# A decoder block on eight cores: per-half waits ahead of the output and down projections, and the exponents' products in another PSUM bank

## The chip, the cores and the metric

The kernel runs on the 8 cores of one Trainium2 chip. Each core computes 1024 tokens (one half of one of the 4 sequences) through the whole layer, with no traffic between cores; a core that has the second half of a sequence recomputes what it needs of the first. The metric is the device time in microseconds (us) of the slowest core.

## What is computed

The reference is one decoder layer, cut here to what matters:

```
u = rmsnorm(h);  proj = u @ w_in              # q k v z xBC dt gate_a gate_s
out_a = attention(rope(q), rope(k), v, sinks) @ w_attn_br
xbc   = silu(causal_conv(xBC, 4 taps))        # x, B, C of the SSD branch
a     = dt * a_neg;  a_cs = cumsum(a) per chunk of 128 tokens
decay = exp(a_cs[l] - a_cs[s]), masked        # "exponents" below
out_s = rmsnorm(ssd(x, B, C, decay) * silu(z)) @ w_ssd_br
merged = sigmoid(gate_a) * out_a + sigmoid(gate_s) * out_s
h += merged @ w_o
h += (silu(f @ w_gate) * (f @ w_up)) @ w_down # f = rmsnorm(h), FFN_HIDDEN = 5632
h += sigmoid(rmsnorm(h) @ w_pg) * (p @ w_pp);  return rmsnorm(h)
```

## The kernel before

Activations lie transposed: 16 blocks of 128 features on the partitions, 1024 tokens in the free dimension. A product of TensorE (PE) covers one half of the tokens, MW = 512 columns, so each block of output features has two units, tg = 0 and tg = 1. A unit of a full projection is 16 matmuls of 128x128 by 512 columns (`proj`, matmul at L601), and it fills one PSUM bank.

PSUM has eight banks of 512 float32 words. A `Banks` object is a ring over some of them: `claim` gives the next bank and, if the ring has gone round, makes PE wait until the evacuation of the unit that held it; `filled(key)` and `freed(key)` are the semaphore values that say so. Every engine's order of work is written out by hand. From the merge stage on, all projections go through one ring `acc` of four banks, so PE can be four units ahead of VectorE (DVE).

The stages that the change touches, in order of time:

- **Convolution and attention stage, ending at 590 us.** The list `TICKS` gives PE's units one by one; a unit of the convolution takes 16 matmuls (`early_proj`, L609). Beside them, at fixed ticks, run the score products (`scores`, L698 and L702, two-bank tile `pair`), the turned probabilities (`probs_turned`, L712), the value products (`values`, L724) and the turned outputs (`outputs_turned`, L732). The small products of this stage share a ring `paux` of two banks (6 and 7). At four ticks, three apart, `exponents` (L741) multiplies the values a by a triangle to give running sums; its bank comes from `paux` too, and DVE empties it in `exponent_split` (L1474 to L1476 read or follow it, L1481 writes the last part), ScalarE (ACT) then writes `exponent_rows` (L1144, L1145). POOL prepares the operand in `rows_of_a` (L1778). Bank 3 is held by the ring `stb`, the prefix states, which are complete before the first of the exponents. On ACT the order in a tick is evacuation (L1088), first tap (L1094), tanh (L1101), then the exponentials of the scores (`exps`, L1110); on DVE exponent_split, the attention's small steps, then the taps (L1413) and the silu (L1433).
- **Merge stage, 778 to 1169 us.** For each of 8 column pairs pc: gate_a, attention branch, gate_s, SSD branch, each with 2 blocks x 2 halves. DVE multiplies the last branch out of PSUM (L1651) and adds into MG (L1653), which raises `s_mg` by one per block and half, 32 in all.
- **Output projection, from 1171 us.** Ahead of it stands `barrier(e, "pe", 2)`: PE drains, signals its end of stage, and waits until all four engines have ended theirs. The other engines have the same barrier. SyncE (SP) waits for the four ends and loads the residual H, 16 blocks of 512 KB, over memory that the merge stage used. DVE adds each unit to H in `add_block` (L1660).
- **Feed-forward.** The 44 blocks of hidden features come in six groups, the first of 4 blocks and five of 8 (`FGROUPS`). A group has its gate and up projections (L601), in pairs of blocks; DVE multiplies each up unit into ACTT (L1698), which raises `s_acc_dve`. Then the group's part of the down projection: 16 output blocks by two halves, each unit `gch` (4 or 8) matmuls (L985) over the group's blocks of ACTT. Ahead of every chunk of down weights PE waits for the last up unit of the group, that of tg = 1. The last group runs all of tg = 0 first and then tg = 1.

The weights are streamed by POOL's DMA queue (L1737) into four buffers of one chunk each; each waits until PE has used the chunk that held the buffer.

Of the kernel before, what the change touches and what calls it, by code (L numbers as in the profile page):

```python
# [147 lines left out]
def build(NT):  # L148
    TK = NT * 128
    MW = min(512, TK)  # L150
    NG = TK // MW
# [30 lines left out]
    with st:  # L182
# [176 lines left out]
        s_paux = sem("early_aux_full")  # L359
# [39 lines left out]
        s_conv = sem("conv_taps")  # L399
        s_th = sem("conv_tanh")  # L400
        s_silu = sem("conv_silu")
        s_arep = sem("exponent_a_by_row")
        s_spl = sem("exponent_split")
        s_lr = sem("exponent_rows")
# [50 lines left out]
        pacc = Banks(pb[0:3], s_pacc, {"act": s_pacc_act, "dve": s_pacc_dve})  # L455
        stb = Banks(pb[3:4], s_st, {"dve": s_st_dve})
        trb = Banks(pb[3:6], s_tr, {"act": s_tr_act, "dve": s_tr_dve})
        prb = Banks([pair], s_pair, {"act": s_pair_act})
        paux = Banks(pb[6:8], s_paux, {"act": s_paux_act, "dve": s_paux_dve})
        xb = Banks(pb[0:1], s_x, {"dve": s_x_dve})  # L460
# [98 lines left out]
        with nc.Block() as block:  # L559
# [3 lines left out]
            def _(e):  # L563
# [172 lines left out]
                def exponents(i):  # L736

                    e.wait_ge(s_arep, i + 1)
                    bk = claim(paux, ("lr", i), "dve")
                    for c in range(4):  # L740
                        ins = e.matmul(out=bk[:, c * 128:(c + 1) * 128], lhsT=arep[:, c, :], rhs=C("tri"), start=True, stop=True)  # L741
                    ins.then_inc(s_paux, 1)

                def x_tokens(n):

# [142 lines left out]
                        outputs_turned(AT_TICK[t])  # L888
                e.drain().then_inc(s_end["pe"], 1)
                e.wait_ge(s_st_dve, stb.given["dve"])  # L890
                z_tokens(0)
                e.wait_ge(s_pacc_act, pacc.given["act"])
                e.wait_ge(s_pacc_dve, pacc.given["dve"])
# [31 lines left out]
                for pc in range(8):  # L925
                    for what, name, off, nk, src, by in (("ga", "w_in", OFF_GA, KC, UT, "act"), ("ab", "w_attn_br", 0, 8, attnT, "dve"),
# [12 lines left out]
                                    elif (cb, tg) == (1, 1):  # L939
                                        rstd_spread()  # L940
                        end_chunk(ci)
                barrier(e, "pe", 2)
                for pc in range(8):
                    wo, ci = chunk(("wo", pc), "w_o", 0, KC, pc * 256, (pc + 1) * 256)
                    for cb in range(2):
                        for tg in range(NG):
                            proj(("wo", pc * 2 + cb, tg), "dve", wo, cb, KC, MG, tg)
                    end_chunk(ci)

# [11 lines left out]
                for gi, (ch0, gch) in enumerate(FGROUPS):  # L961
                    ring = (gi % 2) * 8
                    for pp in range(gch // 2):
                        c0 = (ch0 + pp * 2) * 128
                        for what, name in (("gate", "w_gate"), ("up", "w_up")):
                            w, ci = chunk((what, gi, pp), name, 0, KC, c0, c0 + 256)
                            for cb in range(2):
                                for tg in range(NG):
                                    if gi == 0 and pp == 0 and what == "gate" and cb == 0:
                                        e.wait_ge(s_hu, NU - NG + tg + 1)  # L970
                                    proj((what, gi, pp, cb, tg), "act" if what == "gate" else "dve", w, cb, KC, UT, tg)
                                    if gi == 0 and pp == 0 and what == "gate" and cb == 0:
                                        hsum(0, tg)
                            end_chunk(ci)
                    wdn = {}
                    for tgs in ([(0, 1)] if gi < GL else [(0,), (1,)]):
                        for cp in range(4):
                            if cp not in wdn:
                                wdn[cp] = chunk(("down", gi, cp), "w_down", ch0, ch0 + gch, cp * 512, (cp + 1) * 512)
                            e.wait_ge(s_acc_dve, acc.freed(("up", gi, gch // 2 - 1, 1, NG - 1)))  # L980
                            for cb in range(4):
                                for tg in tgs:
                                    bk = claim(acc, ("down", gi, cp * 4 + cb, tg), "dve")
                                    for k in range(gch):
                                        ins = e.matmul(out=bk[:, 0:MW], lhsT=wdn[cp][0][:, k, cb * 128:(cb + 1) * 128], rhs=ACTT[:, ring + k, tg * MW:(tg + 1) * MW],  # L985
                                                       start=(k == 0), stop=(k == gch - 1))
                                    ins.then_inc(s_acc, 1)
                                    if gi == GL and tg == 1 and cp * 4 + cb == 3:
                                        hsum(1, 0)
                            end_chunk(wdn[cp][1])  # L990
# [350 lines left out]
            def _(e):  # L1341
# [127 lines left out]
                def exponent_split(i):  # L1469

                    key = ("lr", i)
                    ps = paux.bank(key)
                    e.wait_ge(s_paux, paux.filled(key))
                    chain(e.tensor_copy(out=sp1, in_=ps))  # L1474
                    chain(e.scalar_tensor_tensor(out=spx, in0=sp1, scalar=C("rows", 0, 1), in1=ps, op0=ALU.mult, op1=ALU.add))
                    step_free = e.tensor_copy(out=sp2, in_=spx)  # L1476
                    step_free.then_inc(s_paux_dve, 1)
                    e.wait_ge(s_paux_dve, paux.freed(key))
                    if i >= 1:
                        e.wait_ge(s_lr, i)  # L1480
                    e.scalar_tensor_tensor(out=sp3, in0=sp2, scalar=C("rows", 1, 2), in1=spx, op0=ALU.mult, op1=ALU.add).then_inc(s_spl, 1)  # L1481
# [246 lines left out]
            def _(e):  # L1728
# [42 lines left out]
                def rows_of_a(i):  # L1771

                    hf, c0 = i // 2, i % 2 * 4
                    e.wait_ge(s_dt1, 4 + 2)
                    if i >= 1:
                        e.wait_ge(s_paux, paux.filled(("lr", i - 1)))
                    for c in range(4):
                        ins = e.tensor_copy(out=arep[:, c, :].rearrange("p (j s i) -> p j s i", j=4, s=8),  # L1778
                                            in_=bc(dtv_m[:, 1, c0 + c, hf * 16:(hf + 1) * 16].rearrange("p (j i) -> p j i", j=4).unsqueeze(2), [128, 4, 8, 4]))
                    ins.then_inc(s_arep, 1)  # L1780
# [8 lines left out]
                for t in range(NTK):  # L1789
                    what, a, b = TICKS[t]  # L1790
                    if t == 4:
                        e.wait_ge(s_xl[5 % NX], 32)
                        send()
                    if t == 9:
                        e.wait_ge(s_xl[8 % NX], 32)
                        send()
                    if t >= 10:
                        early_weights(t)
                    if open_rope is not None:
                        rw, rb, rt = open_rope  # L1800
                        ts = slice(0, 128) if rw == "kp" else slice(128 + rt * MW, 128 + (rt + 1) * MW)
                        rope_sum(open_rope, QT[:, rb, rt * MW:(rt + 1) * MW] if rw == "q" else KT[:, rb, ts])
                    open_rope = (what, a, b) if what in ("q", "k", "kp") else None
                    if t + 1 in LR_TICK:
                        rows_of_a(LR_TICK[t + 1])
                    if t in RQ_TICK:
                        e.wait_ge(s_lr, 4)
                        e.wait_ge(s_paux, paux.filled(("lr", 3)))
                        e.wait_ge(s_dt1, 4 + 4)
                        e.wait_ge(s_dt2, 4 + 6)  # L1810
                        row_heads(0, RQ_TICK[t])
                    if what == "x":
                        tag, blk = CONVB[a]
                        if b == 0:
                            if a == 0:
                                e.wait_ge(s_u, NJ)
                                e.wait_ge(s_pool, 1)
                            if blk >= 20:
                                e.wait_ge(s_pacc_act, pacc.freed(("h", blk)))
                            elif tag == "m":  # L1820
                                e.wait_ge(s_halo, 1 + [q for q in range(NPB) if CONVB[q][1] == blk][0])
                            if a >= NB:
                                e.wait_ge(s_silu, a - NB + 1)
                            e.tensor_copy(out=pre[a % NB][:, 0:3], in_=halo[:, blk, 0:3]).then_inc(s_head, 1)
                        elif tag == "p":
                            e.wait_ge(s_head, a + 1)
                            e.wait_ge(s_pacc_act, pacc.freed(("x", a, b)))
                            e.tensor_copy(out=halo[:, blk, 0:3], in_=pre[a % NB][:, TK:TK + 3]).then_inc(s_halo, 1)
# [235 lines left out]
```

## Time and profile before

| | |
|---|---|
| median of 3 runs | 2356.91 us (2355.7 to 2482.35) |
| the profiled execution | 2354.59 us, its span on the slowest core (core 5) 2353.0 us |
| spans of cores 0 to 7 | 2350.4, 2346.0, 2349.9, 2348.1, 2351.1, 2353.0, 2349.0, 2350.5 us |
| PE busy | 2249.0 us, 96% of the span |
| DVE, ACT, POOL busy | 44%, 28%, 24% |
| DMA | 82 GB/s on the mean |

PE is the engine that the others wait for from 590 us on. A matmul's busy time is a latency, and matmuls overlap, so times between starts say more than the busy share. The median of the unprofiled runs is 2.3 us above the profiled execution.

### The profile page before, as it was taken

What the parts mean: (1) busy time and instruction counts of PE and PEld (TensorE: products, weight loads), DVE (VectorE), ACT (ScalarE), POOL (GpSimd) and SP (SyncE); (2) the same over time, 40 slices, a digit from 0 to 9 for tenths busy, and PEclk for the clock granted to TensorE, in tenths of its full rate; (3) what the DMA queues carried; (4) which work ended last, traced back from release to release, by engine and by line L of the source; (5) the groups of instructions that cost most, each with busy time, mean ns of one, the idle gap of its engine ahead of it and who ended that gap; (6) DMA issues with size and microseconds to landing.
All of it is one profiled execution on the core that took longest, in us unless ns stands there. A gap on an engine that the chain in (4) does not pass through costs nothing.

```text
span 2353.0 us, 33972 instructions; the slowest of 8 cores (2346.0 to 2353.0 us)
## 1 busy us (share of the span) xinstructions
PE 2249.0 (96%) x12110; PEld 1067.3 (45%) x12110; DVE 1029.7 (44%) x1558; ACT 655.5 (28%) x1122; POOL 570.8 (24%) x630
## 2 busy tenths in 40 slices
PE   4899899989999999999999999999999999999996
PEld 2454445444455444444444444444444444444442
DVE  4457788788898321111133332322322322324535
ACT  3446555666677301010012000000000000002433
POOL 0130000010686311111133222022021021124665
PEclk8999999999999999999999999999999999999998
DMA  9634242433123444434394273433344333464503
GB/s 247 168 70 69 39 64 47 73 51 58 28 51 60 70 76 79 82 71 80 70 222 85 41 130 72 85 75 73 72 82 80 72 72 75 76 119 72 90 10 134
DMA packets 33939, 193.64 MB, mean 82 GB/s; under 512 B 3696, under 2 KB 5104, under 8 KB 13680
## 3 DMA queue, kind: packets, MB, share of 16 engines
q0 software_dynamic: 23360, 154.94, 37.4%
q1 hardware_dynamic: 10416, 36.54, 4.7%
q8 instruction: 102, 1.67, 0.3%
q14 instruction: 61, 0.50, 0.1%
HBM read 338.00 MB, written 8.39 MB: 147 GB/s over the span
## 4 chain that ended last, share of the span: by engine, by line
PE 86%; DVE 5%; ACT 3%; issue 3%; DMA 1%; POOL 1%; DVEq 0%; SPq 0%; ACTq 0%; POOLq 0%
PE pb L601 52%; PE pb L985 13%; PE pb L609 13%; PE pb L778 2%; DVE arena L1413 1%; ACT arena L1110 1%; DMA arena<-xr 1%; DVE arena L1505 1%; PE pb L646 1%; PE pair L698 1%; DVE arena L1521 1%; PE pb L1008 1%; DVE arena L1433 0%; PE pair L702 0%; PE pb L712 0%
## 5 line engine op out<-in xcount | busy, mean ns | idle before, releaser
L601 PE MATMUL pb<-arena 128*128 128x512 bf16 x5632 | 1224.4, 379 | 3.2 <-DVEq L552 2.2
L601 PEld LDWEIGHTS pb<-arena 128*128 128x128 bf16 x5632 | 551.3, 98 | 670.3 <-issue 8.9
L609 PE MATMUL pb<-arena 128*128 128x512 bf16 (+1 forms) x1760 | 397.8, 381 | 0.0
L985 PE MATMUL pb<-arena 128*128 128x512 bf16 x1408 | 305.0, 379 | 6.7 <-DVE arena L1698 6.7
L1311 ACT ACTIVATE arena<-pb 128x512 f32<-128x512 f32 x88 | 52.3, 597 | 787.6 <-DVE pb L1677 787.6
L609 PEld LDWEIGHTS pb<-arena 128*128 128x128 bf16 x1760 | 167.3, 99 | 193.3 <-issue 14.1
L1660 DVE TENSOR_TENSOR arena<-pb,arena 128x512 f32<-128x512 f32 x224 | 154.7, 690 | 228.5 <-PE pb L985 152.3
L985 PEld LDWEIGHTS pb<-arena 128*128 128x128 bf16 x1408 | 137.4, 98 | 174.6 <-issue 10.1
L1677 DVE TENSOR_TENSOR pb<-pb,arena 128x512 f32<-128x512 f32 x120 | 83.8, 699 | 284.6 <-PE pb L601 270.1
L1413 DVE SCALAR_TENSOR_TENSOR arena<-arena 128x1024 f32<-128x1024 f32 x132 | 172.2, 1304 | 27.6 <-ACT arena L1094 18.1
L1698 DVE TENSOR_TENSOR arena<-pb,arena 128x512 bf16<-128x512 f32 x88 | 60.9, 692 | 244.4 <-PE pb L601 244.4
L1927 POOL TENSOR_TENSOR arena<-arena 128x512 f32<-128x512 f32 x88 | 111.0, 1262 | 231.6 <-ACT arena L1311 231.6
L1910 POOL TENSOR_TENSOR arena<-arena 128x512 f32<-128x512 f32 x88 | 111.4, 1266 | 78.9 <-ACT arena L1286 78.0
L1270 ACT ACTIVATE arena<-pb 128x512 f32<-128x512 f32 x64 | 38.2, 597 | 327.3 <-PE pb L601 327.3
L778 PE MATMUL pb<-arena 128*128 128x512 bf16 x512 | 115.7, 379 | 1.1 <-issue 0.5
L1286 ACT ACTIVATE arena<-arena 128x512 f32<-128x512 f32 x96 | 60.2, 628 | 159.0 <-DVE arena L1660 158.8
L1651 DVE TENSOR_TENSOR arena<-pb,arena 128x512 f32<-128x512 f32 x32 | 22.1, 692 | 179.8 <-PE pb L601 179.8
L1737 POOL DMA_DIRECT2D arena<-w_in x52 | 28.8, 555 | 266.3 <-PE pb L609 121.1
L1088 ACT ACTIVATE arena<-pb 128x512 f32<-128x512 f32 x88 | 52.8, 600 | 138.0 <-PE pb L609 138.0
L1644 DVE TENSOR_TENSOR arena<-pb,arena 128x512 f32<-128x512 f32 x32 | 22.1, 691 | 133.5 <-PE pb L601 133.5
L778 PEld LDWEIGHTS pb<-arena 128*128 128x128 bf16 x512 | 48.3, 98 | 55.3 <-issue 2.2
L1737 POOL DMA_DIRECT2D arena<-w_up x22 | 11.7, 532 | 227.5 <-PE pb L985 119.0
(219 smaller groups left out, 1909.1 us busy)
## 6 DMA issues: line engine op xcount, KB each, us to landing
arena<-w_in POOLq DMA_DIRECT2D x52, 1024.0 KB, 10.0
arena<-w_gate POOLq DMA_DIRECT2D x22, 1024.0 KB, 8.9
arena<-w_up POOLq DMA_DIRECT2D x22, 1024.0 KB, 8.9
arena<-w_down POOLq DMA_DIRECT2D x20, 1024.0 KB, 8.8
arena<-xr SPq DMA_DIRECT2D x8, 1024.0 KB, 18.6
arena<-xpr SPq DMA_DIRECT2D x8, 1024.0 KB, 5.3
arena<-w_ssd_br POOLq DMA_DIRECT2D x8, 1024.0 KB, 9.4
arena<-w_o POOLq DMA_DIRECT2D x8, 1024.0 KB, 12.9
```

The source lines that it names most:

```text
L601: ins = e.matmul(out=bk[:, 0:MW], lhsT=wb[:, k, cb * 128:(cb + 1) * 128], rhs=src[:, k, tg * MW:(tg + 1) * MW], start=(k == 0), stop=(k == ...
L609: ins = e.matmul(out=bk[:, 0:b - a], lhsT=wb[:, k, cb * 128:(cb + 1) * 128], rhs=src[:, k, a:b], start=(k == 0), stop=(k == KC - 1))
L778: ins = e.matmul(out=bk, lhsT=UT[:, k, cs], rhs=w[:, k], start=(k == 0), stop=(k == KC - 1))
L985: ins = e.matmul(out=bk[:, 0:MW], lhsT=wdn[cp][0][:, k, cb * 128:(cb + 1) * 128], rhs=ACTT[:, ring + k, tg * MW:(tg + 1) * MW], start=(k = ...
L1088: e.activation(out=pre[n % NB][:, 3 + tg * MW:3 + (tg + 1) * MW], in_=pacc.bank(key)[:, 0:MW], func=AF.Copy).then_inc(s_pacc_act, 1)
L1286: e.activation(out=sq[i % 2], in_=H[:, m, tg * MW:(tg + 1) * MW], func=AF.Square, scale=D ** -0.5).then_inc(s_hq, 1)
L1413: ins = e.scalar_tensor_tensor(out=cacc[s], in0=pre[s][:, j:j + TK], scalar=C("convw", blk * 4 + j, blk * 4 + j + 1), in1=cacc[s], op0=ALU ...
L1660: e.tensor_tensor(out=hv, in0=acc.bank(key)[:, 0:MW], in1=hv, op=ALU.add).then_inc(s_acc_dve, 1)
L1677: e.tensor_tensor(out=bk, in0=bk, in1=rsH[:, tg, :], op=ALU.mult).then_inc(s_gn, 1)
L1698: e.tensor_tensor(out=ACTT[:, ring + pp * 2 + cb, tg * MW:(tg + 1) * MW], in0=acc.bank(key)[:, 0:MW], in1=sgf[cb][tg], op=ALU.mult).then_i ...
L1910: e.tensor_tensor(out=ssum[:, tg, :], in0=ssum[:, tg, :], in1=sq[i % 2], op=ALU.add).then_inc(s_hs, 1)
L1927: e.tensor_tensor(out=sgf[cb][tg], in0=sgf[cb][tg], in1=rsH[:, tg, :], op=ALU.mult).then_inc(s_sr, 1)
```

## The change

Three edits.

1. The products of `exponents` leave the ring `paux` for a new ring `lrb` of one bank, bank 3, with semaphores of its own (`s_lrp` full, `s_lrp_dve` free). The first of them waits for the last prefix state to be out of the bank. The engines that waited on `paux` for them (DVE in `exponent_split`, POOL in `rows_of_a` and ahead of the first `row_heads`) wait on the new semaphore. PE waits for the new ring to be free before z's first product, which takes bank 3 next.
2. Ahead of the output projection PE still drains and signals its end, but doesn't wait for the other engines; the first unit of each half waits until MG of that half is complete.
3. In the down projection the wait ahead of each chunk goes; the first unit of each half waits for the last up product of that half.

```
+        lrb = Banks(pb[3:4], s_lrp, {"dve": s_lrp_dve})
...
                 def exponents(i):
 
                     e.wait_ge(s_arep, i + 1)
-                    bk = claim(paux, ("lr", i), "dve")
+                    if i == 0:
+                        e.wait_ge(s_st_dve, stb.given["dve"])
+                    bk = claim(lrb, ("lr", i), "dve")
                     for c in range(4):
                         ins = e.matmul(out=bk[:, c * 128:(c + 1) * 128], lhsT=arep[:, c, :], rhs=C("tri"), start=True, stop=True)
-                    ins.then_inc(s_paux, 1)
+                    ins.then_inc(s_lrp, 1)
...
                 e.wait_ge(s_st_dve, stb.given["dve"])
+                e.wait_ge(s_lrp_dve, lrb.given["dve"])
                 z_tokens(0)
...
-                barrier(e, "pe", 2)
+                e.drain().then_inc(s_end["pe"], 1)
                 for pc in range(8):
                     wo, ci = chunk(("wo", pc), "w_o", 0, KC, pc * 256, (pc + 1) * 256)
                     for cb in range(2):
                         for tg in range(NG):
+                            if pc == 0 and cb == 0:
+                                e.wait_ge(s_mg, 8 * 2 * NG - NG + tg + 1)
                             proj(("wo", pc * 2 + cb, tg), "dve", wo, cb, KC, MG, tg)
...
-                            e.wait_ge(s_acc_dve, acc.freed(("up", gi, gch // 2 - 1, 1, NG - 1)))
                             for cb in range(4):
                                 for tg in tgs:
+                                    if cp == 0 and cb == 0:
+                                        e.wait_ge(s_acc_dve, acc.freed(("up", gi, gch // 2 - 1, 1, tg)))
                                     bk = claim(acc, ("down", gi, cp * 4 + cb, tg), "dve")
...
                 def exponent_split(i):
 
                     key = ("lr", i)
-                    ps = paux.bank(key)
-                    e.wait_ge(s_paux, paux.filled(key))
+                    ps = lrb.bank(key)
+                    e.wait_ge(s_lrp, lrb.filled(key))
...
-                    step_free.then_inc(s_paux_dve, 1)
-                    e.wait_ge(s_paux_dve, paux.freed(key))
+                    step_free.then_inc(s_lrp_dve, 1)
+                    e.wait_ge(s_lrp_dve, lrb.freed(key))
```

## Rows read from the trace of the kernel before

**Rows 1.** Busy time by stretch, core 5: PE, PEld, DVE, ACT, POOL; PEclk; DMA share; GB/s.
```profile
1300.00:2300.00 1000.00, 993.26 (x4593) 449.40 (x4592) 309.65 (x447) 108.08 (x175) 240.09 (x237) 1.00 0.42 77
```

**Rows 2.** Waits of PE, 770 to 2353 us: us in total, times, longest.
```profile
PE pb L985 <- DVE arena L1698: 6.7, 6, 1.1
PE pb L601 <- DVEq L552: 2.2, 1, 2.2
```

**Rows 3.** Timeline of PE at the first two down projections: start, duration, instruction, idle before.
```profile
1291.74 48.51 PE L601 MATMUL pb<-arena 128*128 128x512 bf16 x224
1341.37 27.79 PE L985 MATMUL pb<-arena 128*128 128x512 bf16 x128 [1.12 <-DVE arena L1698]
1369.00 110.67 PE L601 MATMUL pb<-arena 128*128 128x512 bf16 x512
1480.79 55.41 PE L985 MATMUL pb<-arena 128*128 128x512 bf16 x256 [1.12 <-DVE arena L1698]
```

**Rows 4.** Timeline of DVE around the first down projection.
```profile
1340.43 0.69 DVE L1698 TENSOR_TENSOR arena<-pb,arena 128x512 bf16<-128x512 f32 x1 [2.76 <-PE pb L601]
1343.37 0.69 DVE L1660 TENSOR_TENSOR arena<-pb,arena 128x512 f32<-128x512 f32 x1 [0.17 <-PE pb L985]
```

**Rows 5.** Timeline of all engines from the merge's end into the output projection.
```profile
1168.93 0.69 DVE L1651 TENSOR_TENSOR arena<-pb,arena 128x512 f32<-128x512 f32 x1 [1.97 <-PE pb L601]
1169.73 0.69 DVE L1653 TENSOR_TENSOR arena<-arena 128x512 bf16<-128x512 f32 x1
1170.93 115.81 PE L601 MATMUL pb<-arena 128*128 128x512 bf16 x528 [2.17 <-DVEq L552]
1176.58 0.69 DVE L1660 TENSOR_TENSOR arena<-pb,arena 128x512 f32<-128x512 f32 x1 [6.16 <-DMA arena<-xT]
```

**Rows 6.** Timeline of PE across its other drain, ahead of z's first product.
```profile
586.47 3.62 PE L609 MATMUL pb<-arena 128*128 128x512 bf16 x16
590.56 3.61 PE L778 MATMUL pb<-arena 128*128 128x512 bf16 x16 [0.47 <-issue]
```

**Rows 7.** Timeline of PE around the first two of the exponents.
```profile
461.12 1.13 PE L741 MATMUL pb<-arena 128*128 128x128 f32 x8 [1.43 <-ACT arena L1119]
471.71 0.59 PE L698 MATMUL pair<-arena 128*128 128x512 bf16 x2 [0.99 <-ACT arena L1110]
480.00 0.40 PE L724 MATMUL pb<-arena 128*128 128x65 bf16 x8 [1.89 <-DVE arena L1476]
484.00 0.59 PE L698 MATMUL pair<-arena 128*128 128x512 bf16 x2
```

**Rows 8.** Timelines of DVE and ACT in the same stretch.
```profile
457.69 4.07 DVE L1413 SCALAR_TENSOR_TENSOR arena<-arena 128x1024 f32<-128x1024 f32 x3 [0.31 <-ACT arena L1094]
462.82 0.68 DVE L1474 CAST arena<-pb 128x512 bf16<-128x512 f32 x1
477.77 0.69 DVE L1474 CAST arena<-pb 128x512 bf16<-128x512 f32 x1 [1.63 <-PE pb L741]
482.31 1.54 ACT L1110 ACTIVATE arena<-pair,arena 128x256 bf16<-128x256 f32 x4
```

**Rows 9.** Busy time by stretch, in turn of cores 5, 5, 7, 3 and 4.
```profile
45.00:59.00 14.00, 14.00 (x39) 6.83 (x37) 5.91 (x9) 0.39 (x1) 0.00 (x0) 0.51 0.85 211
...
1169.00:1176.00 7.00, 5.07 (x16) 2.02 (x17) 1.32 (x2) 0.00 (x0) 1.12 (x2) 0.76 0.41 108
...
1169.00:1176.00 7.00, 5.97 (x28) 2.77 (x29) 1.35 (x3) 0.15 (x1) 1.12 (x2) 1.00 0.55 150
...
240.00:262.00 22.00, 19.24 (x126) 9.45 (x124) 16.70 (x28) 10.00 (x16) 1.21 (x5) 1.00 0.30 49
...
240.00:262.00 22.00, 19.15 (x117) 9.28 (x118) 15.10 (x24) 10.97 (x18) 1.22 (x5) 0.92 0.27 49
```

**Rows 10.** Spans and mean granted clock by core, two of eight.
```profile
core 4: 2351.1 us, clock 0.989
core 5: 2353.0 us, clock 0.988
```

**Rows 11.** Timeline of PE at 250 us, core 4: a longer idle time.
```profile
250.86 0.40 PE L724 MATMUL pb<-arena 128*128 128x65 bf16 x8 [2.67 <-DVE arena L1600]
```

More of the change, by code:

```diff
@@ L401, in build @@
         s_silu = sem("conv_silu")
+        s_lrp = sem("exponent_cum_full")
+        s_lrp_dve = sem("exponent_cum_free")
         s_arep = sem("exponent_a_by_row")
@@ L1775, in rows_of_a @@
                     if i >= 1:
-                        e.wait_ge(s_paux, paux.filled(("lr", i - 1)))
+                        e.wait_ge(s_lrp, lrb.filled(("lr", i - 1)))
                     for c in range(4):
@@ L1807, in _ @@
                         e.wait_ge(s_lr, 4)
-                        e.wait_ge(s_paux, paux.filled(("lr", 3)))
+                        e.wait_ge(s_lrp, lrb.filled(("lr", 3)))
                         e.wait_ge(s_dt1, 4 + 4)
```

## The prediction

> **What bounds the kernel.** I went from the busy shares by stretch to PE's waits, and from there to the timelines where they stand. From 1300 to 2300 us PE is busy for 993.26 of 1000 us at a granted clock of 1.00 [rows 1]: matmuls are the bound, and only what PE waits for can be gained. From the merge stage to the end there is little of that, and the change aims at the two largest pieces: 6.7 us in six waits of the down projections for DVE's last up product, and 2.2 us in one wait of the output projection for the stage's end [rows 2]. The stretch before 590 us is another matter. There PE, ACT and DVE pass work round in a circle, and a wait of PE is worth something only where the circle goes through it.
>
> **Down projections.** The reader is to see two numbers in [rows 3]. 512 matmuls take 110.67 us, 0.216 us from start to start; and the second down projection starts 1480.79 − 1369.00 = 111.79 us after the gate's first matmul. Without a wait it would start 512 x 0.216 = 110.5 us after, so a wait costs 1.28 us. Its cause is that DVE takes the last up unit from 1340.43, for 0.69 us [rows 4]. After the change the first down unit reads tg = 0, whose up unit was filled 16 x 0.216 = 3.45 us earlier and is long out; the second unit needs tg = 1 and comes 8 x 0.216 = 1.73 us later, when the 1.28 us have passed. Five groups have 8 blocks: 5 x 1.28 = 6.4 us. The last of them runs all of tg = 0 first, which only adds room. The first group has 4 blocks, so its second unit comes after 0.86 us and still waits 0.42 us: gain 0.86. Together **−7.3 us**. Behind the new wait stand only PE's own units; DVE gets the first down unit earlier, and in the first group it keeps pace with a gap of 0.17 us between evacuations [rows 4], as before. Weight loads wait for PE's use of a buffer, so they move with PE. Bounds: 0 if the halves wait as long, 7.7 with all six whole.
>
> The Trainium skill, "Perfetto Trace Analysis", in its stages of a TensorE instruction, says that a matmul's reported end is an estimate from its size and not an observation. By the idle column, which counts from that end, the term would be 6.7 us instead of 7.3; the starts are what is observed here.
>
> **Output projection.** PE starts 2.17 us after its last matmul's end [rows 5]. Of this the drain stays. The other drain of PE, with a weight wait behind it, shows 0.47 us [rows 6]. MG of tg = 0 is complete one unit earlier; that of tg = 1 is finished at 1169.73 + 0.69 = 1170.42, while the second unit would come at about 1168.76 + 0.47 + 3.45 = 1172.7. So **−1.7 us**; bounds 0 and 2.3 (2.17 and the overlap of 0.16). Who is late next: DVE's first add waits for H until 1176.58 [rows 5]. SP's loads still wait for all four ends, so H doesn't come sooner, while PE's first unit is filled at 1172.7. PE has four banks, 13.8 us of work, and so would be stopped only after 1183. The cover is 5 us; were it gone, H's lateness would take this term back and no more.
>
> **The clock there.** On core 5, the slowest, the granted clock is 0.76 in the 7 us after this wait, on core 7 1.00 [rows 9]; the other six are at 1.00 as well. Core 5's 528 matmuls take 115.81 us against 114.1 at 0.216: the fall from 2.4 to 1.2 GHz costs it 1.7 us. With 0.5 us of idle time I expect no fall: **−1.7 us on core 5**. Core 4 is 1.9 us shorter [rows 10] and had none, so after the change the two are level, near 2342.2.
>
> **Exponents.** Removed from PE: 1.43 us ahead of the first product, 1.89 us of the value product behind the second [rows 7], the same again for the third and fourth, 6.6 us in all. I give it **0 us on the path**. First case: DVE has been busy without a gap since 457.69 and reaches the split at 462.82 on its own [rows 8]; PE's product 1.5 us earlier only lies longer. The next scores start at 471.71 when ACT lets them [rows 7]; PE waits 2.5 us there instead of 1.43 and 0.99. Second case: the exponents start behind scores that ACT releases, so DVE's split waits for them to 477.77 as before; the value product goes earlier, but the next scores start at 484.00, and ACT's exponentials that they need end at 482.31 + 1.54 = 483.85. The 1.89 us becomes 2.05 us in another place. The new one-bank ring is no bound: 477.77 comes 15 us after the previous split, and its copy out takes about 2 us. The wait for the prefix states and the new one before z are met long before. POOL waits for the same products under another name. Bounds: 0 and 6.6 us of gain; 0 because both next steps are released by ACT.
>
> **What these merged idle times may cost.** After 2.67 us of idle time [rows 11] the granted clock fell on five cores, as in core 4's 0.92, and not on three, as in core 3's 1.00 [rows 9]; after 2.17 to 2.27 us on one of eight; after 1.89 us on none. The two new ones of 2.5 us lie between, about even odds on each core, and those of 2.05 us near one in ten. What follows a fall here is on the path: the scores, a projection and the exponents that DVE waits for. A fall costs 1.7 us by the output projection's. With two places on each core and the slowest of four cores within 2 us counting, the likeliest is one fall on the slowest, sometimes two: **+2.2 us**; bounds 0 and 6.8 (all four places).
>
> **Sum.** −7.3 − 1.7 − 1.7 + 0 + 2.2 = −8.5 us against the profiled 2354.59 us: 2346.1. The median of the runs, 2356.91, stands 2.3 us above that execution, so 2348.4, and I say 2348. Own range: 2345 to 2351.
>
> **Rivals.**
> - *No fall on the slow cores.* −10.7 us, 2346. For it: even odds are a guess from eight cores. Chance 0.2.
> - *The exponents' waits were on the path.* If ACT's order shifts with them, 2.9 us (the first and third) to 6.6 us more: 2339 to 2343. Against it: ACT ends 0.15 us before the scores of 484.00. Chance 0.05.
> - *The wait stays.* The half's wait is met no sooner than the old one, or the drain holds PE for the 2.17 us, or H's loads hold the ring: the gain is 2 to 5 us, 2352 to 2355. Against it: 1.28 us against 1.73 of cover. Chance 0.13.
> - *Slower: a long fall.* At 45 to 59 us the granted clock is 0.51 for 14 us [rows 9], which costs 7 us of matmuls. If each new idle time of 2.5 us brought such a fall, two would cost 14 us against 10.7 gained: +3.3 us, 2360. It decides from 5.4 us for each of the two. Against it: the fall at 1171 cost 1.7. Chance 0.04.
> - *Waits of 1.1 us lower the clock too.* Then their removal gives back 6 x 1.7 = 10 us more: 2338. Against it: 1.00 over all of the down stages [rows 1]. Chance 0.02. The Trainium skill, "TensorE: Matmul & The Clock Gate", on a second failure mode, says that small idle times between groups, from cycling through PSUM banks, make the clock go down and up again; the trace speaks against it for waits of this size.
> - That the change doesn't do what it says has no room here: the edits name the two waits that the trace shows. It is in the third case.
>
> The forecast has the remaining 0.56.
>
> **Numbers.** Forecast and first rival lie in 2344 to 2351. With the persisting wait the range goes up to 2355, with part of the exponents' gain down to 2343. About 2% (47 us) is what a measurement of this kernel can tell from no change; no case reaches it: same 0.97, faster 0.02, slower 0.01.
>
> **What would show it.** Right: L985 without a wait for L1698 except some 0.4 us in the first group; L601 behind the drain after 0.5 us; scores at the same distances round the exponents, with idle times of 2.5 us and some falls of the clock there. Wrong: the stretch from 441 to 590 us shorter or longer by more than 3 us, or DVE adding later than the ring allows at 1183 us.

## The result, and the profile after

The changed kernel takes 2352.43 us (median of all 18 runs) against 2356.78 us of the kernel before (18 runs on the same chip). The ratio is 0.9979, with a 95% interval of 0.997 to 0.9987: 4.9 us less (0.0021 x 2356.8), with bounds of 3 and 7. The forecast was 2348, a gain of 8.5, in a range of 2343 to 2355. By the 2% that the prediction names this is no change, as it said. In some runs, and on cores 0 to 3 in the profiled execution of one experiment, halves_tail, the cores of a die had a lower clock; the ratios, the ranges of runs and every comparison below leave these out. The profiled execution took 2352.77 us, its slowest core is now core 2.

The page's first line and two of its groups, which answer to [rows 2]:

```profile
span 2351.2 us, 33955 instructions; the slowest of 8 cores (2344.6 to 2351.2 us)
...
L604 PE MATMUL pb<-arena 128*128 128x512 bf16 x5632 | 1222.7, 379 | 1.5 <-DVE arena L1520 1.0
...
L994 PE MATMUL pb<-arena 128*128 128x512 bf16 x1408 | 305.2, 379 | 0.3 <-DVE arena L1707 0.3
```

The down projections (now L994) wait 0.3 us in all instead of 6.7, and the full projections (now L604) no longer wait for the stage's end. What became of the waits before 590 us is in PE's waits, which for the exponentials (ACT) were 10.2 us in ten before and are 18.0 us in twelve now. First the kernel before (core 5), then the changed one (core 2):

```profile
PE pair L698 <- ACT arena L1110: 10.2, 10, 3.4
...
PE pair L701 <- ACT arena L1119: 18.0, 12, 3.4
```

The timeline of PE (core 2) at the output projection and the first two down projections, beside [rows 3, 5]:

```profile
1176.71 114.12 PE L604 MATMUL pb<-arena 128*128 128x512 bf16 x528 [0.48 <-issue]
...
1344.18 1.03 PE L994 MATMUL pb<-arena 128*128 128x512 bf16 x4
1345.50 26.92 PE L994 MATMUL pb<-arena 128*128 128x512 bf16 x124 [0.29 <-DVE arena L1707]
1372.26 110.67 PE L604 MATMUL pb<-arena 128*128 128x512 bf16 x512
1482.76 55.42 PE L994 MATMUL pb<-arena 128*128 128x512 bf16 x256
```

528 matmuls now take 114.12 us and not 115.81, so the clock doesn't fall there. The first unit of the first group (4 matmuls) goes ahead, the second waits shortly, and the second group starts 1482.76 − 1372.26 = 110.50 us after its gate instead of 111.79.

The timeline of PE round the exponents (now L746), core 2, beside [rows 7]:

```profile
461.97 1.05 PE L746 MATMUL pb<-arena 128*128 128x128 f32 x8
...
474.25 0.95 PE L701 MATMUL pair<-arena 128*128 128x512 bf16 x2 [2.76 <-ACT arena L1119]
...
476.50 4.24 PE L612 MATMUL pb<-arena 128*128 128x512 bf16 x16
480.58 1.05 PE L746 MATMUL pb<-arena 128*128 128x128 f32 x8
...
487.97 1.01 PE L701 MATMUL pair<-arena 128*128 128x512 bf16 x2 [2.19 <-ACT arena L1119]
...
510.25 0.59 PE L701 MATMUL pair<-arena 128*128 128x512 bf16 x2 [2.73 <-ACT arena L1119]
...
521.95 0.86 PE L701 MATMUL pair<-arena 128*128 128x512 bf16 x2 [2.19 <-ACT arena L1119]
```

No exponent waits for its bank, and the time is idle again ahead of the scores, in four pieces. After three of them the scores take 0.86 to 1.01 us instead of 0.59: TensorE runs at 1.2 GHz. The busy times by stretch show it as the granted clock (the third number from the end), on core 2 after the first, second and fourth idle time and not after the third:

```profile
470.00:480.00 10.00, 7.24 (x35) 3.08 (x34) 7.18 (x10) 6.53 (x11) 0.00 (x0) 0.83 0.00 1
486.00:494.00 8.00, 6.03 (x25) 2.20 (x26) 6.00 (x7) 3.32 (x8) 0.19 (x1) 0.79 0.27 55
504.00:514.00 10.00, 7.28 (x39) 3.00 (x36) 8.49 (x12) 7.13 (x12) 1.75 (x7) 1.00 0.57 105
520.00:530.00 10.00, 8.05 (x51) 4.05 (x52) 6.40 (x10) 5.69 (x11) 0.99 (x2) 0.83 0.00 0
```

To see where the time went I cut every core's span at the starts of instructions that all kernels have: the last product of the running sums ("sums", L627 before, at 439 us), z's first product (L778, 590 us), the spread of rstd (L920, 793 us), the product of the square sum that stands inside the last group's down projection (L955, 2183 us) and the first product of the per-layer stage (L1008, 2208 us). The table gives the stretches in us; a range is over the eight cores.

| kernel | sums to z | z to spread | spread to square sum | per-layer stage to the end |
|---|---|---|---|---|
| before | 151.0 to 151.1 | 201.7 to 202.3 | 1389.0, core 5: 1390.7 | 144.3 to 145.3 |
| changed | 154.0 to 155.8 | 201.7 to 202.7 | 1380.0 | 144.8 to 147.2 |
| halves | 151.1 to 151.2 | 201.7 to 202.9 | 1380.0 | 145.1 to 147.0 |
| bank_alone | 154.0 to 155.7 | 202.6 to 203.0 | 1389.0 | 144.3 to 145.3 |
| bank_filled | 151.2 to 151.4 | 201.6 to 201.9 | 1380.0 | 144.3 to 146.9 |
| down_alone | 151.0 to 151.1 | 201.7 to 203.0 | 1381.7 | 144.7 to 145.5 |
| wo_alone | 151.0 to 151.2 | 201.7 to 202.1 | 1387.3 | 144.7 to 147.0 |

The 25.0 us between the third column's end and the last column are equal in all kernels.

So the two halves' edits gave 9.0 us on every core, and 10.7 on core 5. Against that stand 2.9 to 4.7 us at the exponents, up to 1.0 behind them and about 1.5 in the last stage.

### The profile page after: what moved, and what is told of

Same layout as the page of the kernel before. It is cut to its first block, busy times and chain, and to the rows that moved or that the text cites. A ratio compares the mean times of both kernels' runs of the same rounds, so it can differ in the third digit from the quotient of the medians.

```text
span 2351.2 us, 33955 instructions; the slowest of 8 cores (2344.6 to 2351.2 us)
## 1 busy us (share of the span) xinstructions
PE 2253.3 (96%) x12110; PEld 1069.8 (45%) x12110; DVE 1028.9 (44%) x1558; ACT 655.7 (28%) x1122; POOL 572.4 (24%) x630
## 4 chain that ended last, share of the span: by engine, by line
PE 88%; DVE 4%; ACT 3%; issue 2%; DMA 1%; POOL 1%; SPq 0%; DVEq 0%; ACTq 0%; POOLq 0%
PE pb L604 52%; PE pb L612 14%; PE pb L994 13%; PE pb L783 3%; ACT arena L1119 1%; DMA arena<-xr 1%; DVE arena L1422 1%; PE pair L701 1%; PE pb L649 1%; PE pb L1017 1%; PE pair L705 0%; PE pb L715 0%; DVE arena L1530 0%; DVE arena L1442 0%; DVE arena L1514 0%
## 5 line engine op out<-in xcount | busy, mean ns | idle before, releaser
L604 PE MATMUL pb<-arena 128*128 128x512 bf16 x5632 | 1222.7, 379 | 1.5 <-DVE arena L1520 1.0
L604 PEld LDWEIGHTS pb<-arena 128*128 128x128 bf16 x5632 | 550.8, 98 | 667.4 <-issue 5.0
L994 PE MATMUL pb<-arena 128*128 128x512 bf16 x1408 | 305.2, 379 | 0.3 <-DVE arena L1707 0.3
L1669 DVE TENSOR_TENSOR arena<-pb,arena 128x512 f32<-128x512 f32 x224 | 154.8, 691 | 217.7 <-PE pb L994 144.7
L994 PEld LDWEIGHTS pb<-arena 128*128 128x128 bf16 x1408 | 137.7, 98 | 167.0 <-issue 1.3
```

Source lines behind the costliest of these rows:

```text
L604: ins = e.matmul(out=bk[:, 0:MW], lhsT=wb[:, k, cb * 128:(cb + 1) * 128], rhs=src[:, k, tg * MW:(tg + 1) * MW], start=(k == 0), stop=(k == ...
L1669: e.tensor_tensor(out=hv, in0=acc.bank(key)[:, 0:MW], in1=hv, op=ALU.add).then_inc(s_acc_dve, 1)
```

## The experiments

Theory 1: the lost gain is TensorE at 1.2 GHz after the idle times which the exponents' edit merges. Theory 2: the halves' gain is given back later. Theory 3: the new ring's order itself costs time.

**halves**: edits 2 and 3 only; the ring `lrb` and its semaphores are left out, and the exponents claim `paux` as before.

```
-                barrier(e, "pe", 2)
+                e.drain().then_inc(s_end["pe"], 1)
...
+                                    if cp == 0 and cb == 0:
+                                        e.wait_ge(s_acc_dve, acc.freed(("up", gi, gch // 2 - 1, 1, tg)))
```

> Edits 2 and 3 alone; the exponents stay in the ring paux. First theory (the clock: the changed kernel's lost gain is TensorE at 1.2 GHz after the merged idle times round the exponents): from the running sums' product to z's first product 151.1 us on every core, as before, no fall of the granted clock between 441 and 590 us, and from the merge to the first feed-forward unit 1380.0 us as in the changed kernel; 9 us below before, about 2347.5, and 4 us below the changed kernel. Second theory (the gain of the halves is given back after 590 us, as the other stretches of the changed kernel were 1.0 and 1.3 us longer): these two stretches stay longer here too, and the time is 2350 or more.

Measured: ratio 0.9963 to before (0.995 to 0.9977), its runs 2346.5 to 2347.8 us. The exponents' stretch is 151.1 to 151.2 us and has no fall of the clock on any core. By the ratio the kernel is 8.7 us below before and, by the two ratios, 3.8 us below the changed kernel; the intervals of the two touch (0.9977 against 0.997), but the runs do not (2346.5 to 2347.8 against 2348.7 to 2353.3 us). So edit 1 costs the time of that stretch, which theories 1 and 3 both say. Theory 2 has a part: the last stage is 1.5 us longer on six cores of eight, which is looked at below.

**bank_alone**: edit 1 only.

```
+        lrb = Banks(pb[3:4], s_lrp, {"dve": s_lrp_dve})
-                    bk = claim(paux, ("lr", i), "dve")
+                    bk = claim(lrb, ("lr", i), "dve")
...
                 barrier(e, "pe", 2)
```

The barrier and the down projections' wait are as before.

> Edit 1 alone. Clock theory: slower than before, the stretch from the running sums to z's first product 154 to 156 us against 151.1, with two or three falls of the granted clock on each core at the idle times of 2.76 and 2.19 us; time 2359 to 2361. Rival (the new ring gives a little and the loss is elsewhere): 2355 to 2357, stretch within 0.5 us of 151.1.

Measured: ratio 1.002 (1.001 to 1.003), its runs 2358.3 to 2361.6 us: slower by 4.7 us by the ratio. All cores have 154.0 to 155.7 us in the exponents' stretch, and some 1.0 us more than most cores before up to the spread. The core at 155.7 is the one with three falls. Its timeline of PE:

```profile
473.58 0.96 PE L701 MATMUL pair<-arena 128*128 128x512 bf16 x2 [2.76 <-ACT arena L1116]
...
475.84 4.23 PE L612 MATMUL pb<-arena 128*128 128x512 bf16 x16
...
487.30 1.01 PE L701 MATMUL pair<-arena 128*128 128x512 bf16 x2 [2.19 <-ACT arena L1116]
```

Edit 1 is a loss on its own, as large as expected. Whether it is the clock or the order, this run can't tell.

**bank_filled**: the changed kernel with matmuls in the four idle times.

```
+        FILL_AT = {DTM + 8: (0, 8), DTM + 10: (1, 6), DTM + 14: (2, 8), DTM + 16: (3, 6)}
...
+                    if t in FILL_AT:
+                        e.wait_ge(s_lrp_dve, lrb.freed(("lr", FILL_AT[t][0])))
+                        filler(FILL_AT[t][1], pb[3])
                     if t in SC_TICK:
                         scores(SC_TICK[t])
```

`filler(n, bank)` issues n matmuls of `identb` by 512 columns of `UT` into the bank; no engine reads them. The fillers below are the same.

> The changed kernel, with 8, 6, 8 and 6 matmuls of 512 columns put into the four idle times ahead of scores (into bank 3, after its release; nothing reads them). They add 28 matmuls, 6 us of PE's work at full clock. Clock theory: no fall of the granted clock there, the stretch from the running sums to z's first product back to 151.1 us, and the kernel 3 to 4.5 us faster than the changed one in spite of more work, near 2348. Rival (the order round the exponents costs the time by itself, or PE's work is what counts): 154 us or more, up to 160, and 2352 to 2358.

Measured: 2346.7 us (2346.0 to 2347.7), ratio 0.9964 to before (0.9952 to 0.9977), against 0.9979 (0.997 to 0.9987) of the changed kernel without filler, whose runs take 2348.7 to 2353.3 us. The stretch is 151.2 to 151.4 us on all cores. The timeline of PE (core 5), where L832 is the filler, and the busy times of its first stretch:

```profile
469.00 1.89 PE L832 MATMUL pb<-arena 128*128 128x512 bf16 x8
471.93 0.59 PE L702 MATMUL pair<-arena 128*128 128x512 bf16 x2 [1.03 <-ACT arena L1128]
...
481.87 1.46 PE L832 MATMUL pb<-arena 128*128 128x512 bf16 x6
484.22 0.59 PE L702 MATMUL pair<-arena 128*128 128x512 bf16 x2 [0.90 <-ACT arena L1128]
```

```profile
470.00:480.00 10.00, 8.88 (x67) 4.88 (x65) 7.72 (x10) 7.09 (x12) 1.62 (x6) 1.00 0.14 19
```

The scores still start where ACT lets them, 471.93 and 484.22 against 471.71 and 484.00 before [rows 7], the order and the bank are those of the change, and 28 more matmuls made the kernel 3.5 us faster by the two ratios (0.0015 x 2356.8), whose intervals touch while the runs do not. The clock was the cost, the order costs at most 0.3 us: theory 3 falls. That the new bank gains nothing shows here too.

**down_alone**: edit 3 only, one execution.

```
-                            e.wait_ge(s_acc_dve, acc.freed(("up", gi, gch // 2 - 1, 1, NG - 1)))
...
+                                    if cp == 0 and cb == 0:
+                                        e.wait_ge(s_acc_dve, acc.freed(("up", gi, gch // 2 - 1, 1, tg)))
```

> Edit 3 alone. By the prediction's sum: from the merge to the first feed-forward unit 1389.0 (cores without a fall) as before up to the output projection, all of the down projections together 7.3 us less: that stretch to the fifth group's end 1381.7. A wait for L1698 is left only in the first group, 0.3 us. Rival (most of the halves' 9.0 us comes from the output projection): 1384 or more.

Measured: 1381.7 us against 1389.0, so 7.3 us. Its timeline of PE (core 7) at the first group:

```profile
1339.45 1.03 PE L986 MATMUL pb<-arena 128*128 128x512 bf16 x4
1340.73 26.92 PE L986 MATMUL pb<-arena 128*128 128x512 bf16 x124 [0.26 <-DVE arena L1699]
```

The second unit starts 1340.73 − 1339.45 = 1.28 us after the first, which alone takes 0.86: 0.42 us late. Its last stage is 144.7 to 145.5 us, as before. The execution takes 2347.1 us, no more than halves with edit 2 on top (2346.5 to 2347.8 us).

**wo_alone**: edit 2 only, one execution.

```
-                barrier(e, "pe", 2)
+                e.drain().then_inc(s_end["pe"], 1)
...
+                            if pc == 0 and cb == 0:
+                                e.wait_ge(s_mg, 8 * 2 * NG - NG + tg + 1)
```

> Edit 2 alone. By the prediction's sum: from the merge to the first feed-forward unit-and-down stretch 1387.3 us against 1389.0, with no fall of the clock at the output projection on any core. On the tail: if the fall of the clock ahead of the last product, which six of eight cores of the two halves' edits show and none of the kernels with the old output projection, comes from where the tail lands, cores here may show it too (tail 146.5 us instead of 144.9), which would take back the 1.7 us; if it takes the 9 us of both edits, none shows it.

Measured: 1387.3 against 1389.0, so 1.7 us on every core, and no fall of the clock behind it; the execution takes 2354.7 us. But the last stage has 146.4 to 147.0 us on five cores and 144.7 to 145.0 on three. The difference is in the last product of all; timeline of PE on core 0 and then on core 1:

```profile
2330.17 3.60 PE L960 MATMUL pb<-arena 128*128 128x512 f32 x4 [1.29 <-ACT arena L1288]
...
2332.63 1.95 PE L960 MATMUL pb<-arena 128*128 128x512 f32 x4 [1.29 <-ACT arena L1288]
```

Behind the same idle time of 1.29 us the product takes 3.60 or 1.95 us. On the five cores the granted clock fell once more ahead of it. None of the 24 cores of before, bank_alone and down_alone had that; five of eight here, six of eight each in halves and in the changed kernel. On these cores edit 2 gives back nearly all that it gains. But edit 2 is not enough for it. The three cores without the fall here (1, 2 and 6) are those that took 261.7 to 261.8 us from the first product of the running sums to the last, some 1900 us earlier; the other five took 260.5 to 260.9 us. In bank_filled, too, exactly the cores at 261.7 to 261.9 us go without it, while in the changed kernel this does not order the cores. So the fall goes with how a core came to the last stage. Why it comes with the 1.7 us of this edit and not with the 7.3 us of edit 3 the runs don't say.

**halves_tail**: edits 2 and 3, and a few matmuls in the last stage's idle times.

```
+                filler(3, pb[7])
                 hsum(2, 1)
...
+                        if i == NU * (n + 1) - late:
+                            filler(4, pb[7])
                         e.wait_ge(s_hq, i + 1)
```

> Edits 2 and 3, with 3 matmuls put ahead of the last square sum's product and 4 ahead of its last two summands, into a bank nobody reads. Clock theory: the last product takes 2.0 us and not 3.5, the stretch from the first per-layer product to the end 144.9 us on all cores instead of 146.5 on most, and the time 1 to 1.5 us below the halves' edits, about 2346. Rival (filler only delays the tail): 147 us or more and 2348 to 2349.

Measured: ratio 0.996 (0.9946 to 0.9974), its runs 2343.9 to 2347.4 us. On cores 4 to 7 the last stage took 144.9 to 145.5 us. The last product on core 5:

```profile
2323.41 1.03 PE L826 MATMUL pb<-arena 128*128 128x512 bf16 x4
2324.86 1.95 PE L967 MATMUL pb<-arena 128*128 128x512 f32 x4 [0.42 <-ACT arena L1297]
```

The mechanism is as expected on the four cores. The gain in the whole time, 0.7 us by the ratios, lies within their intervals: not shown.

**halves_z**: edits 2 and 3, with 14 matmuls where PE waits 4 us for DVE at the start of the SSD stage, one execution.

```
+                    if n == 0:
+                        filler(14, pb[6])
                     if n + 1 < NS:
                         x_tokens(n + 1)
```

> Edits 2 and 3, with 14 matmuls in the 3.97 us of idle time ahead of the second token block of the SSD stage. If the fall of the clock to 1.2 GHz there is on the path, the stretch from z's first product to the spread of rstd goes from 201.7 to about 200.5 us; if that stretch is held by VectorE, it stays 201.7 and only the cores at 202.0 to 202.9 come down to it.

Measured: no core shows a fall there any more (the granted clock of 598 to 612 us is 1.00 instead of 0.76 in halves on core 6), and the stretch is 202.1 to 202.2 us on all, so neither 200.5 nor 201.7; the execution takes 2347.0 us. The filler itself began 1.4 us late and delayed the tokens' product by 0.45 us, measured from z's first product, so without the fall nothing was won: 201.7 and 0.45 make the 202.1. The falls that follow this wait are free where they are short; the cores at 202.6 to 203.0 us in other kernels had a longer one, up to 1 us dearer.

**halves_filled**: edits 2 and 3 with the fillers of the last two, and 12 matmuls ahead of the second scores.

```
+                    if t == X0 + 3:
+                        filler(12, pb[3])
```

> Edits 2 and 3 with the tail's and the SSD stage's fillers, and 12 matmuls in the 3.39 us of idle time ahead of the second scores. Each fall of the clock costs at most 1.7 us. Clock theory: the start up to the running sums 1 to 2 us shorter, the tail 144.9, the time 2343 to 2346. Rival (falls whose stretch is held by VectorE or ScalarE are free): equal to the kernel with the tail's filler within 1 us.

Measured: ratio 0.9948 (0.9931 to 0.9966), its runs 2343.0 to 2344.1 us, 12 us below before and below every one of the runs of halves (2346.5 to 2347.8, on another chip). Against the kernel with the tail's filler alone it is 2.8 us by the ratios, more than the rival's 1 us, but their intervals overlap and so do the runs (from 2343.9 us there): in the whole time the rival isn't ruled out. The timelines of PE ahead of the second scores, of the kernel before (core 5) and of this one (core 0):

```profile
189.47 1.01 PE L698 MATMUL pair<-arena 128*128 128x512 bf16 x2 [3.39 <-ACT arena L1110]
...
190.96 5.81 PE L609 MATMUL pb<-arena 128*128 128x512 bf16 x16
```

```profile
189.03 2.75 PE L826 MATMUL pb<-arena 128*128 128x512 bf16 x12
192.59 0.59 PE L698 MATMUL pair<-arena 128*128 128x512 bf16 x2 [0.81 <-ACT arena L1125]
...
193.44 3.63 PE L609 MATMUL pb<-arena 128*128 128x512 bf16 x16
```

With the filler (L826) the scores take 0.59 us instead of 1.01 and the projection 3.63 instead of 5.81. From the first running sums' product to the last, 256.1 to 259.4 us against 260.3 to 261.8 in halves, which shows the gain in that stretch; the last stage is 144.4 to 144.9 us on all eight cores. Of all versions this one has the lowest times, and it leaves the exponents in their old ring.

## Why the prediction was right and where it was wrong

**Down projections: right.** −7.3 us by start-to-start times, 7.3 measured alone on every core, with 0.42 us left in the first group as worked out. The idle column's 6.7, which counts from a matmul's estimated end, was the lesser figure.

**Output projection: right.** −1.7 us, 1.7 measured; the drain leaves 0.48 us. H came late as said and harmed nothing, as this row of DVE (core 2) shows: PE's fifth unit would need the first bank only at 1176.71 + 13.8 = 1190.5.

```profile
1183.50 0.69 DVE L1669 TENSOR_TENSOR arena<-pb,arena 128x512 f32<-128x512 f32 x1 [5.60 <-DMA arena<-xT]
```

**The clock there: right for core 5** (1390.7 to 1380.0, 10.7 us), and no core falls there in any kernel with the edit. That gain is one core's, in one execution; that it counts over the runs, as the sum had it, isn't shown.

**Exponents at 0 us: right.** The scores ahead of the first exponents stand in these rows of PE's timeline, of the kernel before (core 5) and of the changed one (core 2):

```profile
451.07 0.59 PE L698 MATMUL pair<-arena 128*128 128x512 bf16 x2 [1.34 <-ACT arena L1110]
```

```profile
453.52 0.59 PE L701 MATMUL pair<-arena 128*128 128x512 bf16 x2 [1.34 <-ACT arena L1119]
```

To the scores two further on it was 471.71 − 451.07 = 20.64 us and is 474.25 − 453.52 = 20.73. The idle times came at 2.76 and 2.19 us, where I had worked out 2.5 and 2.05.

**What the merged idle times cost: the mis-sized term.** The prediction had +2.2 us, one fall on the slowest core, sometimes two, by odds read from the length of an idle time. What stands in its place: every core had two or three falls. A fall is nearly as dear as estimated: 487.97 − 474.25 = 13.72 us between scores against 12.29 before, so 1.4 us where 1.7 was said. The count was wrong, and the odds were wrong in kind:

| idle time ahead | fell, of cases (changed kernel) |
|---|---|
| 2.73 to 2.78 us | 6 of 16 |
| 2.18 to 2.21 us | 12 of 16 |

The 2.05 us places, given near one in ten, were the worse ones. By place, in order of time, 2, 4, 4 and 8 of the eight cores fell: the last wait, of 2.19 us, was followed by a fall on every core, the second, as long, on half of them. In the kernel before the same length was followed by a fall on one core of eight. So the length of one wait, at this size, does not order the cases; and eight cores that run the same program in one execution may be no eight separate trials. The term measures 2.9 to 4.7 us: 3.0 to 3.2 us on six cores with two falls, 4.6 and 4.7 us on the two with three, and one of these is the slowest. The prediction named a stretch longer by more than 3 us as a sign of being wrong, and that sign came.

**Two terms that were missing.** The fall at the start of the SSD stage got longer on six cores, which cost up to 1.0 us. And the last stage got about 1.5 us longer on six cores, by a fall ahead of the last product; only kernels with the output projection's edit have it, and the cause stays open. The prediction looked for falls only where the change makes idle time, and one came 1150 us later behind an idle time that it doesn't touch.

**The sum**, core 5 before against core 2 after: +2.44 before the sums (this point lies at 434 to 442 us over all kernels and cores; what sets it isn't shown), +4.63 exponents, +0.41 to the spread, −10.65, and +1.34 in the last stage, so −1.8 us in the two profiled executions and −4.9 over the runs. The forecast itself had 2345 to 2351 as its own range, and the measured 2352.4 us lies above that. It lies in the stated 2343 to 2355 only because that range was widened for the rival of a wait that stays, so there the range held by luck. That rival names 2 to 5 us, but its mechanism is not what happened: the waits went, but for some 0.4 us in the first group, as worked out. The rival without falls, 2346, is what halves and bank_filled show (2346.5 to 2347.8 and 2346.0 to 2347.7). The long fall of the slower rival did not come.

The Trainium skill, "TensorE: Matmul & The Clock Gate", on its second failure mode, says that small idle times between groups of matmuls make the clock go down and up. The prediction set this aside, by a granted clock of 1.00 behind waits of 1.1 us. That still stands for the down projections; behind waits of 2.2 and 2.7 us round the exponents these runs agree with it, 18 falls of 32.

## What to carry to other kernels

A wait that is taken away where another engine sets the pace only moves; ask where the idle time collects, since TensorE's clock may fall behind it and cost more than the wait was worth. Count every place where it collects as able to fall, on every core: here it fell behind 2.2 us in 12 of 16 cases, and in the last stage behind 1.29 us. Look for falls in the later stages too, since the slowest core sets the time. A few matmuls without use, put into such an idle time in a bank nobody needs, are a test of that, and a cure where TensorE is on the path; at the start of the SSD stage they gained nothing and cost 0.45 us. Where PE does bound, let each half wait for its own half, and size the gain by the starts of matmuls.

## What the runs showed of the hardware

Adding 28 matmuls of 512 columns, 6 us of work, made a kernel 3.5 us faster by the ratios (2346.0 to 2347.7 against 2348.7 to 2353.3 us). The same product of four float32 matmuls behind the same 1.29 us of idle time took 3.60 us on one core and 1.95 on its neighbour in one execution. And a fall of the clock costs only what is on the path: 1.4 us between scores, nothing measurable after the SSD stage's 4 us wait where the fall was short, and up to 1.0 us where it was longer.
